# Opening convolutions and norms at later jobs, exp of the running sums computed once and loaded, and the last group's chunks spread wider

**Profiler page.** How to read it: one execution, slowest core, us unless ns; L and a number is a source line. 1 busy time by engine, 2 the same in 40 slices (tenths; PEclk the granted TensorE clock), 3 DMA queues, 4 the chain that set the end, 5 groups by cost and what they waited for, 6 DMA issues and landing times.

```text
span 2495.6 us, 42883 instructions; the slowest of 8 cores (2460.2 to 2495.6 us)
## 1 busy us (share of the span) xinstructions
PE 2341.6 (94%) x17168; PEld 1446.9 (58%) x17168; DVE 1138.4 (46%) x1920; ACT 902.9 (36%) x1451; POOL 267.6 (11%) x502
## 2 busy tenths in 40 slices
PE   6979999999998779999999999999999999999996
PEld 3545556555564445555566566666666666666664
DVE  4621574637645657777751274223213311331258
ACT  4443464646546676556653232100110011001133
POOL 1010210201110121111100000000000000000102
PEclk8778999999999899999999999999999999999998
DMA  8222424433242266797656564444444444444533
GB/s 220 97 36 49 87 54 92 81 62 77 61 93 48 45 128 144 183 204 184 170 103 161 117 148 81 69 76 68 73 71 70 75 68 75 70 71 74 87 58 144
DMA packets 163187, 241.60 MB, mean 97 GB/s; under 512 B 34064, under 2 KB 110608, under 8 KB 162992
## 3 DMA queue, kind: packets, MB, share of 16 engines
q0 software_dynamic: 38448, 131.71, 32.3%
q1 hardware_dynamic: 123392, 105.67, 14.5%
q10 hardware_dynamic: 1152, 1.48, 0.2%
HBM read 333.47 MB, written 37.05 MB: 148 GB/s over the span
## 4 chain that ended last, share of the span: by engine, by line
PE 82%; ACT 6%; DVE 6%; issue 3%; DMA 1%; DVEq 0%; ACTq 0%; POOL 0%; SPq 0%; POOLq 0%
PE ps L705 29%; PE ps L2011 19%; PE ps L2029 17%; PE ps L1998 5%; PE ps L669 2%; PE ps L730 2%; PE ps L652 1%; PE ps L759 1%; DVE arena L1579 1%; PE ps L791 1%; ACT arena L1244 1%; DMA arena<-w_in 1%; PE ps L919 1%; PE ps L2039 1%; ACT L1089 1%
## 5 line engine op out<-in xcount | busy, mean ns | idle before, releaser
L705 PE MATMUL ps<-arena 128*128 128x364 bf16 (+5 forms) x5760 | 956.6, 323 | 3.7 <-ACT arena L1064 2.3
L705 PEld LDWEIGHTS ps<-arena 128*128 128x128 bf16 (+1 forms) x5760 | 556.1, 99 | 345.0 <-issue 31.0
L2011 PE MATMUL ps<-arena 128*128 128x364 bf16 (+1 forms) x3072 | 475.6, 317 | 0.0
L2029 PE MATMUL ps<-arena 128*128 128x364 bf16 x2816 | 435.8, 317 | 0.0
L2011 PEld LDWEIGHTS ps<-arena 128*128 128x128 bf16 x3072 | 300.2, 98 | 174.9 <-issue 0.6
L2029 PEld LDWEIGHTS ps<-arena 128*128 128x128 bf16 x2816 | 274.7, 98 | 160.5
L2077 ACT ACTIVATE arena<-ps 128x728 f32<-128x728 f32 (+1 forms) x128 | 72.8, 621 | 753.0 <-PE ps L2011 753.0
L2137 DVE TENSOR_TENSOR arena<-arena 128x1088 bf16<-128x1088 f32 x64 | 82.7, 1292 | 379.0 <-ACT arena L2077 379.0
L2153 DVE TENSOR_TENSOR arena<-ps,arena 128x728 f32<-128x728 f32 x112 | 79.8, 748 | 249.3 <-PE ps L2029 249.3
L1681 POOL DMA_DIRECT2D arena<-w_in x72 | 39.9, 555 | 841.5 <-PE ps L705 505.0
L1998 PE MATMUL ps<-arena 128*128 128x364 bf16 (+1 forms) x768 | 120.4, 320 | 3.5 <-ACT arena L1209 3.5
(11 more groups left out here) (235 smaller groups left out, 2314.2 us busy)
## 6 DMA issues: line engine op xcount, KB each, us to landing
arena<-w_in POOLq DMA_DIRECT2D x72, 512.0 KB, 6.0
arena<-w_up POOLq DMA_DIRECT2D x64, 512.0 KB, 5.5
arena<-w_down POOLq DMA_DIRECT2D x64, 512.0 KB, 5.6
arena<-ac_dram SPq DMA_DIRECT2D x32, 512.0 KB, 6.5
s_ssd<-arena SPq DMA_DIRECT2D x16, 1024.0 KB, 6.6
arena<-w_out POOLq DMA_DIRECT2D x32, 512.0 KB, 6.8
arena<-xm SPq DMA_DIRECT2D x12, 728.0 KB, 9.9
arena<-xr SPq DMA_DIRECT2D x16, 544.0 KB, 4.9
```

The costliest lines, as they stand in the source:

```text
L705: i = e.matmul(out, lhsT=wt[:, kc, :], rhs=xn[:, kc, c0:c0 + n], start=kc == 0, stop=kc == 15)
L2011: m = e.matmul(bks[:, ti, 0:nt], lhsT=sl[:, kc, :], rhs=hpT[:, kc, t0:t0 + nt], start=kc == 0, stop=kc == 15)
L2029: m = e.matmul(bks[:, ti, 0:nt], lhsT=sl[:, jc, :], rhs=hbuf[:, jc, t0:t0 + nt], start=jc == 0, stop=jc == 15)
```

**Starting point.**

| what | value |
|---|---|
| time, median of 3 | 2474.37 us (2473.97 to 2846.84) |
| the profiled execution's own time | 2497.13 us |
| its span on the slowest core (core 1) | 2495.6 us |
| spans of the 8 cores | 2460.2 to 2495.6 us |
| TensorE busy | 2341.6 us (94%) |
| VectorE busy | 1138.4 us (46%) |
| ScalarE busy | 902.9 us (36%) |
| median granted clock, die 0 and die 1 | 0.970 and 0.981 |

**Computes.**

```
proj = rmsnorm(x) @ w_in          # gate_lru, x_lru, z, x/B/C, dt
xl   = causal_conv(x_lru);  h = rglru(xl);  lru_out = rmsnorm(h * gelu(gate_lru))
xbc  = silu(causal_conv(xbc_raw))
acum = cumsum(dt * A)             # within a chunk, for each head
y_diag = (C @ B^T * exp(acum_i - acum_j) * dt) @ x
y_off  = (C @ h_start) * exp(acum)
ssd_out = grouped_rmsnorm((y_diag + y_off + d_skip * x) * silu(z))
x = x + [lru_out, ssd_out] @ w_out
x = x + square(relu(rmsnorm(x) @ w_up)) @ w_down
```

**Patch.**

- The convolutions of the opening group move from jobs 21 to 26 to jobs 24 to 33, with different pieces at different jobs; the convolution of C joins that table. The third tail tile gets storage of its own (`tail_open`, in a buffer that is free at the time) and its own semaphore.
- `exp(acum)` is computed once for all heads on 32 partitions (`eab`, 32x1024 in bf16), stored to DRAM, and loaded broadcast for each chunk straight into `Eo` by SyncE. The 32 exponentials of 128x1024 on ScalarE are gone.
- The norm of a chunk on VectorE, and the store of its output, move from the job of `RSTD_N` to the next one (`NORM_N`), or stay in that job, behind the other chunk work, where another chunk's sum of squares falls on it.
- In the last group chunks start at job 10 and are 5.25 jobs apart (before: job 12, 4.5 apart in pairs of 4 and 5), and decoding begins 4 jobs later. TensorE and ScalarE run the heads' side work of a job ahead of the chunk's, not behind it.

```diff
-OPEN_CONV = {("P", 0, "B"): 21, ("P", 0, 1): 21, ("M", 0, "B"): 22, ("M", 0, 1): 24}
+OPEN_CONV = {("M", 0, "B"): (24, 24, 24), ("P", 0, "B"): (25, 26, 27), ("P", 0, 1): (25, 26, 27), ("M", 0, 1): (28, 29, 30), ("M", 0, "C"): (31, 32, 33)}
 CONV_AT = [{} for _ in range(6)]
...
             for _ti in range(3):
-                _n = OPEN_CONV.get(_key, 3 * _i + 4) + _ti
+                _n = OPEN_CONV[_key][_ti] if _key in OPEN_CONV else 3 * _i + 4 + _ti
                 _q, _n = (_p, _n) if _n < len(JOBS[_p]) else (_p + 1, _n - len(JOBS[_p]))
...
-PRE_N = [None] + [[12 + (11 * c) // 3 for c in range(9)]] * 3 + [[12 + 9 * (c // 2) + 4 * (c % 2) for c in range(9)]]
+PRE_N = [None] + [[12 + (11 * c) // 3 for c in range(9)]] * 3 + [[10 + (21 * c) // 4 for c in range(9)]]
 POST_N = [None] + [[n + 2 for n in PRE_N[1]]] * 3 + [[n + 2 for n in PRE_N[4]]]
...
 EXP_N = [None] + [[n + (1 - n) % 3 for n in SEG_N[p]] for p in range(1, 5)]
-DEC_N = HEAD0 + 50
+DEC_N = HEAD0 + 54
...
 STATES_N = LAST_SSQ_N + 2
+NORM_N = [{n + 1 - any(n <= x < n + 1 and k != c for x, k in SSQ_N[p].items()): c for n, c in RSTD_N[p].items()} for p in range(5)]
...
     ea_dram = dscr("ea_dram", [32, 64])
+    eo_dram = dscr("eo_dram", [32, 1024], BF16)
...
         RB_IN = sem_ring("rb_loaded", 2)
+        EO_OUT, EO_IN = sem("exp_acum_stored", 16), sem_ring("exp_acum_loaded", 2)
         SB_IN = sem_ring("state_loaded", 3)
...
         TL_OUT = sem_ring("tail_stored", 2)
+        TL_OPEN = sem("tail_of_opening_stored", 16)
         PH_OUT = sem("p_ssd_stored", 16)
...
         h0T = A.alloc([128, 16, 16], F32)
+        tail_open = h0T.rearrange("p h s -> p (h s)")[:, 0:67]
         tmp16 = A.alloc([128, 16], F32)
...
         eac = A.alloc([32, 64], F32)
+        eab = A.alloc([32, 1024], BF16)
...
                         pe_dt_turns(e, w, n)
+                    if p == 4 and n >= HEAD0:
+                        pe_pairs(e, w, n)
                     pe_first(e, w, p - 1, n)
...
                     if p == 4 and n >= HEAD0:
-                        pe_pairs(e, w, n)
                         if 0 <= n - DEC_N < 80:
...
                 e.copy(out=samples_of(u)[:, :, 3:7], in_=by_seq(b[:, 300:364]))
-                if m >= 2:
-                    w.wait_ge(TL_OUT[m % 2], "tail", m - 2)
-                i = e.copy(out=tailst[m % 2], in_=b[:, 297:364])
+                i = e.copy(out=tail_open if m == 2 else tailst[m], in_=b[:, 297:364])
             i.then_inc(*AC.ev("evt", *key, ti))
...
                     e.copy(out=samples_of(u)[:, :, 3:7], in_=by_seq(ps_all[:, 2, 300:364]))
-                    if m >= 2:
-                        w.wait_ge(TL_OUT[m % 2], "tail", m - 2)
+                    w.wait_ge(TL_OUT[m % 2], "tail", 0 if m == 4 else m - 2)
                     i = e.copy(out=tailst[m % 2], in_=ps_all[:, 2, 297:364])
...
                         w.wait_ge(DV, "seg", 3, 4)
-                        w.wait_ge(AC, "eo", 3, 4)
                     if t >= 2:
...
             e.activation(out=eac, in_=acum[:, c0:c0 + 64], func=AF.Exp).then_inc(*AC.ev("eac"))
+            e.activation(out=eab, in_=acum[:, NPRE:NPRE + SQ0], func=AF.Exp).then_inc(*AC.ev("eab"))
...
                 w.wait_ge(PE, "y", *prev)
-            if c < 8:
-                w.wait_ge(RB_IN[chunk_no(g, c) % 2], "rb", g, c)
-                e.activation(out=Eo[s], in_=Rbs[rb_place(g, c)], func=AF.Exp).then_inc(*AC.ev("eo", g, c))
             w.wait_ge(DV, "seg", g, c)
...
                         continue
+                    if p == 4 and n >= HEAD0:
+                        act_pairs(e, w, n)
                     if n in RSTD_N[p]:
...
                     if p == 4 and n >= HEAD0:
-                        act_pairs(e, w, n)
                         if n - DEC_N == 81:
...
                 w.wait_ge(EA_OUT, "ea")
+                w.wait_ge(EO_OUT, "eo")
             wt = tokP[0:q, c, 8 * g:8 * g + 8].unsqueeze(2).to_broadcast([q, 8, 64])
...
             if c < 8:
-                w.wait_ge(AC, "eo", g, c)
+                w.wait_ge(EO_IN[chunk_no(g, c) % 2], "eo", g, c)
                 e.tensor_tensor(out=Eo[s], in0=Eo[s], in1=Cs[g % 2][:, c0:c0 + 128].unsqueeze(1).to_broadcast([128, 8, 128]), op=MUL).then_inc(*DV.ev("csc", g, c))
...
                         dve_dt_turns(e, w, n)
+                    if n in NORM_N[p] and n not in RSTD_N[p]:
+                        dve_chunk_norm(e, w, *NORM_N[p][n])
                     dve_first(e, w, p - 1, n)
...
                         dve_chunk_pre(e, w, p - 1, PRE_N[p].index(n))
-                    if n in RSTD_N[p]:
-                        dve_chunk_norm(e, w, *RSTD_N[p][n])
                     if n in SEG_N[p]:
                         dve_seg(e, w, p - 1, SEG_N[p].index(n))
+                    if n in NORM_N[p] and n in RSTD_N[p]:
+                        dve_chunk_norm(e, w, *NORM_N[p][n])
                     if p == 4 and n >= HEAD0:
...
                 w.wait_ge(PE, "cv", "M", *DIAGS[s - 4])
+                if s == 4:
+                    w.wait_ge(PE, "cv", "P", *DIAGS[0])
             for k in range(4):
...
             w.wait_ge(AC, "ev", *key, 1)
-            e.dma_start(out=o_tail[t if g == 4 else 16 + ssd_channel(g, t)], in_=tailst[m % 2]).then_inc(*TL_OUT[m % 2].ev("tail", m))
+            o = o_tail[t if g == 4 else 16 + ssd_channel(g, t)]
+            if m == 2:
+                e.dma_start(out=o, in_=tail_open).then_inc(*TL_OPEN.ev("tail", m))
+            else:
+                e.dma_start(out=o, in_=tailst[m % 2]).then_inc(*TL_OUT[m % 2].ev("tail", m))
         def sp_dt(e, w):
+            w.wait_ge(TL_OPEN, "tail", 2)
             w.wait_ge(DV, "sd")
...
             e.dma_start(out=ea_dram, in_=eac).then_inc(*EA_OUT.ev("ea"))
+            w.wait_ge(AC, "eab")
+            e.dma_start(out=eo_dram, in_=eab).then_inc(*EO_OUT.ev("eo"))
             w.wait_ge(DC_OUT, "dc")
...
                 w.wait_ge(EA_OUT, "ea")
+                w.wait_ge(EO_OUT, "eo")
                 w.wait_ge(DV, "toks")
...
                 w.wait_ge(DV, "seg", *before)
-                if before[1] < 8:
-                    w.wait_ge(AC, "eo", *before)
             e.dma_start(out=Rbs[rb_place(g, c)][0:q, :, 0:q], in_=ac_dram[8 * g:8 * g + 8, c0:c0 + q].partition_broadcast(q)).then_inc(*RB_IN[chunk_no(g, c) % 2].ev("rb", g, c))
+
+        def sp_eo(e, w, g, c):
+            before = two_before(g, c)
+            if before:
+                w.wait_ge(PE, "y", *before)
+            e.dma_start(out=Eo[chunk_no(g, c) % 2], in_=eo_dram[8 * g:8 * g + 8, 128 * c:128 * c + 128].partition_broadcast(128)).then_inc(*EO_IN[chunk_no(g, c) % 2].ev("eo", g, c))
...
                         sp_rb(e, w, p - 1, 1)
+                        sp_eo(e, w, p - 1, 0)
+                        sp_eo(e, w, p - 1, 1)
+                    if n in POST_N[p][0:6]:
+                        sp_eo(e, w, p - 1, POST_N[p].index(n) + 2)
                     if n == POST_N[p][7]:
                         sp_state_out(e, w, p - 1)
-                    if n in RSTD_N[p]:
-                        sp_u(e, w, *RSTD_N[p][n])
+                    if n in NORM_N[p]:
+                        sp_u(e, w, *NORM_N[p][n])
                     for c in range(2, 9):
...
```

**Forecast.** The prediction took TensorE, 94% busy, to bound the kernel. Opening 13, exponentials 4 and last group 14 us sum to 31 us, taking 2474 to 2443 us, range 2424 to 2462.

**Outcome.** Faster: a run takes 1.0% less time than it did.

The changed kernel takes 0.9898 of the time before, 95% interval 0.9875 to 0.992: 25 us less, about 2449 us against 2474 (its own three executions behind the ratio read 2446.4, 2446.5 and 2450.3 us). Forecast was 2443 us. Some executions ran with one die at a lower granted clock and took some per cent longer, so ratios are taken without them. The two profiled spans are 47 us apart, 2495.6 and 2448.6 us, because the profiled execution of before was a long one (2497.13 us against a median of 2474).

A forecast was written before the change was run, and what follows sets the result against it.

The forecast's parts named there:

- the three terms: Gains summed in the forecast: opening 13 us, exponentials 4 us, last group 14 us; together 31 us.
- TensorE sets the time: Whole span: TensorE, 94% busy, bounds it; only its idle time in the SSD and RG-LRU stages and lower clock are winnable.
- The opening, forecast 13 us: Opening: own tail buffer wins the 7.0 us dt wait, separate convolution jobs some 6 us of other waits.
- The exponentials, forecast 4 us: Groups 1 to 3: ScalarE loses 33 us, mostly slack, so 4 us won; a lead of some jobs should hide loads.
- The last group, forecast 14 us: Last group: wider spacing thins ScalarE's queue, pairs first let TensorE issue ahead; 14 us of 40.5 us waits.
- The slower way that I named: Chunk loads 1 us late each in SyncE's queue (32 us), norm and decode waits some 10 us: 2485 us; no separate chance.

**Why the prediction was right, and where its terms were not.**

The forecast was 31 us faster, 2443 us, range 2424 to 2462. It came to 25 us, about 2449 us (ratio 0.9898, 0.9875 to 0.992). The main cause is the opening: with its two parts alone (a tail tile with storage of its own, and convolutions spread over jobs 24 to 33) the kernel took 2454.26 us against 2475.6 before, 21 us. All else in the change was worth some 4 us more on the slowest core and 10 as a mean over the cores (2445.7 to 2436.0), though on cores 4 to 7 it shortened single stretches by 30. So the total was near by luck: none of the three terms that made it was.

- **TensorE sets the time, so only its idle time and its clock can be won.** Right. In the last 75 us of the opening TensorE (core 7) was busy 63.89 us at a granted clock of 0.92 before, and 71.89 at 0.98 with the opening alone changed.
- **The opening, forecast 13 us: 7 for the tail, 6 for the convolutions.** The mechanism was right and the second number too small. The tail storage alone measured 8.2 us (2466.23 against 2474.43): ScalarE no longer stood 4.5 us for a tail store ahead of its work on dt, for which TensorE waited. The spread then took off 12 more (2454.26 against 2466.23, on two chips; 10.0 in the traces). I had counted 6 of 21 us of waits for convolution banks, when all 8.5 us of them in the opening went. Most of the rest is the clock: the projection matmuls between the waits had taken up to 4.3 us for 16, and took 2.6.
- **The exponentials, forecast 4 us in groups 1 to 3, hidden loads.** Mis-sized in the stretch, and wrong on where it ends. The groups gained 7 to 12 us in the trace and the last group's chunks 7; yet with the exponentials put back on ScalarE the kernel took 2449.33 us, the same as with the change. As a mean over the cores the removal is worth 5 us (2441.0 to 2436.0), not visible in the slowest one. No engine waited for the new loads, though they landed slowly (13.4 us in the median on the slowest core): that they are hidden was right. But they made others late. The stores of the chunks' output landed after 4.3 to 7.4 us where they took 3.6 to 4.6 with the exponentials put back; on the slowest core of the profiled execution VectorE waited 17.4 us for them, and groups 1 to 3 took 456.6 us, against 441 on cores 4 to 7. And the one exponential over all heads lengthened a wait of TensorE in the opening from 2.6 to 3.5 us, for 1 to 3 us of the opening.
- **The last group, forecast 14 us, from spacing and from pairs placed first.** This is the step that failed. Its chunks did get 19.5 us faster (175.3 to 155.8 us), more than I had counted. But I read the gain off one stretch and let it run to the end. There 6.0 us were lost at the start of decoding and 11.7 at the start of the output projection, so that over the whole last group and the heads 1.6 us were left on cores 4 to 7 (4.7 as a mean over all eight). Wider spacing, which I had named as a source of the gain, did not pay: with the old spacing put back the kernel took 2440.49 us, 8 us less than the change, of which the traces explain 2. Of the 19.5 us, 7 belong to the exponentials and 3 to the spacing; the other 10 are left for the heads' work ahead of the chunks' or the norm's later job, and neither was run by itself.
- **The slower way that I named: new loads late, and norm and decode moved back leave waits, 42 us.** The first half came in another form, as late stores and not late loads (above). The second half happened, at 11.7 us. Decoding four jobs later puts four loads of 1 MB ahead of the small store of head 13 in SyncE's queue. A gelu waits for the buffer that this store empties, TensorE for the PSUM bank that the gelu empties. With that one store in GpSimd's queue the kernel took 2438.99 us (0.9859), 10 us less. The store's way from ready data to landing shrank from 20.8 to 11.5 us. The Trainium skill says in "DMA: Bandwidth & Descriptors", section "Queues, rings and completion order", that each DMA engine takes the descriptors of one ring in order, though a later one may finish first; the trace agrees in direction, but 4.7 of the 20.8 us are SyncE still issuing the loads. But putting decoding back to its old jobs gained nothing (2448.29 us), since TensorE then waited 16.0 us for the decay factors of decoding, which are loaded behind 3 states. Decoding had to move once the chunks ran faster, for its loads need 24 to 34 us of issuing after the last chunk.

In short: the opening won 21 us, 8 more than forecast. The new waits of the last group, 17.7 us together, turned a 19.5 us gain into almost nothing, and late stores hid a part of the exponentials' gain on the slowest core. That these misses offset each other within 6 us of the forecast is luck.

**What to carry to other kernels.**

A stretch that gets shorter pays only if the next resource is ready sooner too: before counting a gain inside a pipeline, look for the first load that starts by an event (here, the last chunk's end) and not by a job number, and see whether the gain reaches past it. When an engine's step is moved by some jobs, list what it puts ahead of in each in-order DMA queue; a small store whose landing frees a buffer shouldn't stand behind megabytes of loads. And stagger the first use of a shared PSUM bank over jobs: taking one blocking copy and three crowded jobs out of the opening was worth 21 of the 25 us, and with the idle gaps the lower clock went too (0.89 to 0.93 before on cores 4 to 7, 0.98 with the opening alone). New small loads can hurt without anyone waiting for them: look at what else lands in their time.

**What the runs showed of the hardware that was not expected.**

- The chunk exponentials' load in small pieces slows other transfers of its time. Packets under 512 B went from 34064 to 67360. Against the kernel with the exponentials put back, the median landing over the eight cores rose from 3.6-4.6 us to 4.3-7.4 us for the 128 KB stores of the chunks' output, from 6.1-7.5 to 6.8-9.8 for the broadcast sums, and from 6.5-7.1 to 6.9-8.1 for the 512 KB weight slabs. The Trainium skill, "DMA: Bandwidth & Descriptors", section "Specifications", puts the least size for full rate at 512 B, and the landing times agree in direction. TensorE never waited for these loads themselves, but through the stores it did.
- A store of 272 KB issued at 1189.1 us, 6 us behind 4 MB of loads in the same queue, let its waiter go at 1205.3 us, 16 us later. The median for such stores in that run is 8.1 us.
- Idle gaps of 3 to 4 us in TensorE could be followed by slower matmuls: in the kernel before, on core 7, the same 16 matmuls of 128x364 took 4.30 us right behind a gap of 3.08 us and 2.64 us behind the next one, of 2.08 us, with the granted clock of the stretch at 0.92. Some of the opening's gain is this.
- The slowest core hides small gains: the mean of the cores fell by 29.3 us (2465.3 to 2436.0, on two chips), the time of the slowest by 25.
